# Both heads of a pair at once in neighbourhood attention: 64-row score matmuls, 64-column value matmuls

**Trace summary.** How to read it: one execution, slowest core, us unless ns; L and a number is a source line. 1 busy time by engine, 2 the same in 40 slices (tenths; PEclk the granted TensorE clock), 3 DMA queues, 4 the chain that set the end, 5 groups by cost and what they waited for, 6 DMA issues and landing times.

```text
span 1429.8 us, 26346 instructions
## 1 busy us (share of the span) xinstructions
PE 1379.2 (96%) x10442; PEld 1296.1 (91%) x10442; DVE 819.1 (57%) x1743; ACT 681.5 (48%) x1500; POOL 226.4 (16%) x191
## 2 busy tenths in 40 slices
PE   5999999999999999999999998999999999999998
PEld 4898989899899989899978887999999999999998
DVE  6466655656665655756455544756866423766422
ACT  4453736455363636455365554345655312555311
POOL 1020110202020020200211321000244102444100
PEclk8999999999999999999999999999999999999999
DMA  9542333232332333133434221542133322422232
GB/s 312 195 134 73 106 112 91 83 111 79 93 110 87 106 93 109 40 105 88 136 127 125 65 61 45 192 124 59 45 82 81 88 75 60 114 78 75 82 89 67
DMA packets 202305, 142.92 MB, mean 100 GB/s; under 512 B 9488, under 2 KB 187960, under 8 KB 201928
## 3 DMA queue, kind: packets, MB, share of 16 engines
q1 hardware_dynamic: 202183, 141.25, 33.2%
HBM read 125.19 MB, written 16.42 MB: 99 GB/s over the span
## 4 chain that ended last, share of the span: by engine, by line
PE 75%; DVE 11%; ACT 7%; issue 2%; DMA 2%; SPq 2%; DVEq 0%; ACTq 0%
PE ps L1172 23%; PE ps L1668 15%; PE ps L1705 11%; PE ps L1471 7%; PE ps L1398 2%; PE ps L1603 2%; PE ps L1567 1%; PE ps L1342 1%; DVE tri L2542 1%; PE ps L1405 1%; PE ps L1557 1%; PE ps L1246 1%; PE ps L1510 1%; PE ps L1417 1%; DVE tri L2583 1%
## 5 line engine op out<-in xcount | busy, mean ns | idle before, releaser
L1172 PE MATMUL ps<-hT_r,WAH_r 128*128 128x320 f32 x912 | 228.4, 331 | 5.6 <-ACT zs L2001 2.4
L1172 PE MATMUL ps<-xT_r,WAH_r 128*128 128x320 f32 x912 | 207.5, 309 | 0.0
L1172 PEld LDWEIGHTS ps<-hT_r,WAH_r 128*128 128x128 f32 x912 | 145.0, 189 | 24.8 <-issue 11.5
L1172 PEld LDWEIGHTS ps<-xT_r,WAH_r 128*128 128x128 f32 x912 | 152.6, 188 | 0.0
L1172 PE MATMUL ps<-hT_r,W_r 128*128 128x320 f32 x592 | 133.9, 309 | 0.0
L1705 PE MATMUL ps<-a_part,W_r 128*128 128x320 f32 x704 | 132.4, 310 | 0.4 <-DVE naT_r L2856 0.4
L3073 POOL TENSOR_TENSOR gm<-sqkq,dt 128x1280 f32<-128x1280 f32 x8 | 23.5, 2936 | 573.0 <-DVE Xc L2578 502.6
L1705 PEld LDWEIGHTS ps<-a_part,W_r 128*128 128x128 f32 x704 | 110.2, 188 | 0.6 <-DVE naT_r L2856 0.6
L1668 PE MATMUL ps<-t_big_r,W_r 128*128 128x320 f32 x380 | 107.2, 310 | 0.5 <-ACT naT L2245 0.5
L1668 PE MATMUL ps<-b_part,W_r 128*128 128x320 f32 x456 | 101.4, 309 | 1.4 <-DVE oT_r L2843 1.4
L1172 PEld LDWEIGHTS ps<-hT_r,W_r 128*128 128x128 f32 x592 | 99.1, 189 | 0.0
(11 more groups left out here) (438 smaller groups left out, 3344.3 us busy)
## 6 DMA issues: line engine op xcount, KB each, us to landing
oT<-in_ffn_w SPq DMA_DIRECT2D x44, 512.0 KB, 5.1
W<-in_w_in SPq DMA_DIRECT2D x36, 512.0 KB, 3.8
WAH<-in_w_ada SPq DMA_DIRECT2D x18, 1024.0 KB, 6.6
naT<-in_w_in SPq DMA_DIRECT2D x24, 512.0 KB, 4.0
oT<-in_ffn_w SPq DMA_DIRECT2D x16, 704.0 KB, 4.6
ext_dram<-naT SPq DMA_DIRECT2D x28, 320.0 KB, 3.9
GCB<-gc_dram SPq DMA_DIRECT2D x7, 640.0 KB, 4.4
W<-in_w_pa SPq DMA_DIRECT2D x8, 512.0 KB, 3.6
```

The costliest lines, as they stand in the source:

```text
L1172: m = e.matmul(ps[:, bank + b, 0:n], w[:, k, :], x[:, k, a:a + n], start=k == 0 and i == 0, stop=k == KD - 1 and i == 2, skip_group_check= ...
```

**Starting point.**

- time, median of 3 runs: 1432.13 us (1429.06 to 1433.52)
- profiled execution: 1431.7 us, span 1429.8 us
- TensorE matmul busy: 1379.2 us (96%)
- VectorE busy: 819.1 us (57%)
- ScalarE busy: 681.5 us (48%)
- GpSimd busy: 226.4 us (16%)
- mean granted TensorE clock: 0.991

**Reference program.**

```python
def na_context(q, k, v):
    logits = jnp.einsum('bqhd,bkhd->bhqk', q, k, preferred_element_type=jnp.float32)
    p = jax.nn.softmax(logits, axis=-1).astype(v.dtype)
    return jnp.einsum('bhqk,bkhd->bqhd', p, v).reshape(b, l, NA_W)

def na_latent(q, k, v, k_ctx, v_ctx, rpb):      # neighbourhood of 8 x 16 on an 8 x 64 grid, plus all context keys
    ...
    s_nb = jnp.einsum('bpcqhd,bpkcshd->bhpcqks', qb, kg, preferred_element_type=jnp.float32)
    bias = rpb[:, row_off[:, None, None, :, None], col_off[None, :, :, None, :]]
    s_nb = jnp.where(col_mask[:, :, None, :], s_nb + bias.astype(jnp.float32), -jnp.inf)
    s_ctx = jnp.einsum('bpcqhd,bjhd->bhpcqj', qb, k_ctx, preferred_element_type=jnp.float32)
    m = jnp.maximum(jnp.max(s_nb, axis=(-2, -1)), jnp.max(s_ctx, axis=-1))
    e_nb = jnp.exp(s_nb - m[..., None, None])
    e_ctx = jnp.exp(s_ctx - m[..., None])
    denom = jnp.sum(e_nb, axis=(-2, -1)) + jnp.sum(e_ctx, axis=-1)
    o = (jnp.einsum('bhpcqks,bpkcshd->bpcqhd', e_nb.astype(v.dtype), vg, preferred_element_type=jnp.float32)
         + jnp.einsum('bhpcqj,bjhd->bpcqhd', e_ctx.astype(v.dtype), v_ctx, preferred_element_type=jnp.float32))
    o = o / jnp.moveaxis(denom, 1, -1)[..., None]
```

**Modification.** The units are now ordered by pair, tile and head, so that two neighbouring units are the two heads of one tile. The queries are held once, without zeros. The scores of both heads are made together, each with a contraction over its own 64 rows, in two PSUM banks. The values of both heads are multiplied together, each into its own 64 rows of the output, alternating chunk by chunk; one copy takes both. GpSimd makes the bias tile by tile and head by head, and signals each.

```diff
-UNITS = [(p, hh, c) for p in range(KP) for hh in range(2) for c in range(NT)]
+UNITS = [(p, hh, c) for p in range(KP) for c in range(NT) for hh in range(2)]
...
-PE_NEXT = {0: "sums q", 1: "sums k", 2: "sums c", 3: "turn v", 4: "turn c", 8: "turn k"}
+PE_NEXT = {1: "sums q", 2: "sums k", 3: "sums c", 4: "turn v", 5: "turn c", 9: "turn k"}
...
-            def score(g):
+            def scores(j):
...
-                if g >= 2:
-                    wait(dve_na, f"-max {g - 2}")
-                q = qz[:, p % 2, hh, c * P:(c + 1) * P]
+                if j:
+                    wait(dve_na, f"-max {2 * j - 1}")
+                own = ckT[:, p % 2, :] if c < CT else kn[:, p % 2, LAT:TOK]
+                halves = [(hh, slice(64 * hh, 64 * hh + 64)) for hh in range(2)]
                 if tiles:
-                    keys = kn[:, p % 2, tiles[0] * P:(tiles[-1] + 1) * P]
-                    e.matmul(ps[:, g % 2, at:at + len(tiles) * P], q, keys, start=True, stop=True, skip_group_check=True)
-                own = ckT[:, p % 2, :] if c < CT else kn[:, p % 2, LAT:TOK]
-                m = e.matmul(ps[:, g % 2, 3 * P:4 * P], q, own, start=True, stop=True, skip_group_check=True)
-                pe_na.done(m, f"score {g}")
+                    for hh, r in halves:
+                        keys = kn[r, p % 2, tiles[0] * P:(tiles[-1] + 1) * P]
+                        e.matmul(ps[:, hh, at:at + len(tiles) * P], qn[r, p % 2, c * P:(c + 1) * P], keys, start=True, stop=True, skip_group_check=True)
+                for hh, r in halves:
+                    m = e.matmul(ps[:, hh, 3 * P:4 * P], qn[r, p % 2, c * P:(c + 1) * P], own[r, :], start=True, stop=True, skip_group_check=True)
+                pe_na.done(m, f"scores {j}")
...
-                for j, (b, t) in enumerate(chunks):
-                    m = e.matmul(ps[:, 4, 0:P], vrow_n[:, p % 2, t, :], PT[:, g % 2, b * P:(b + 1) * P],
-                                 start=j == 0, stop=j == len(chunks) - 1, skip_group_check=True)
-                pe_na.done(m, f"PV {g}")
+                wait(act_na, f"PT {2 * j + 1}")
+                for i, (b, t) in enumerate(chunks):
+                    for hh in range(2):
+                        r = slice(64 * hh, 64 * hh + 64)
+                        m = e.matmul(ps[r, 4, 0:P], vrow_n[:, p % 2, t, r], PT[:, hh, b * P:(b + 1) * P],
+                                     start=i == 0, stop=i == len(chunks) - 1, skip_group_check=True)
+                pe_na.done(m, f"PV {j}")
...
+            for j in range(PAIRS_OF_HEADS):
+                shared(4 * j)
+                turn_P(2 * j)
+                if j + 1 < PAIRS_OF_HEADS:
+                    scores(j + 1)
+                shared(4 * j + 1)
+                for_next_pair(2 * j)
+                turn_P(2 * j + 1)
+                shared(4 * j + 2)
+                values(j)
+                shared(4 * j + 3)
+                for_next_pair(2 * j + 1)
...
-                if g >= 2:
-                    out(g - 2)
+                if g >= 3 and g % 2:
+                    out(g // 2 - 1)
...
-                for hh in range(2):
-                    half = slice(64 * hh, 64 * hh + 64)
-                    m = e.scalar_tensor_tensor(qz[half, p % 2, hh, :], features(p)[half, 0, :], cols[half, GQ:GQ + 1], rows_[half, 0, :], ALU.mult, ALU.mult)
-                dve_na.done(m, f"qz {p}")
+                if p == 1:
+                    e.wait_ge(strip_e, NE * (H - 1) + NE_LAST + 1)
+                dve_na.done(e.scalar_tensor_tensor(qn[:, p % 2, :], features(p)[:, 0, :], cols[:, GQ:GQ + 1], rows_[:, 0, :], ALU.mult, ALU.mult), f"qz {p}")
...
-            def bias_of(p, hh):
-                e.wait_ge(ld_bias[hh], (p + 1) * (16 * ROWS))
+            def bias_of(p, c, hh):
+                if c == 0:
+                    e.wait_ge(ld_bias[hh], (p + 1) * (16 * ROWS))
                 if p:
-                    e.wait_ge(dve_na.sem, dve_na.after(f"-max {(p - 1) * NU + NT * (hh + 1) - 1}"))
+                    e.wait_ge(dve_na.sem, dve_na.after(f"-max {(p - 1) * NU + 2 * c + hh}"))
```

More of the change, by code:

```diff
@@ L181 @@
 NU = 2 * NT
-UNITS = [(p, hh, c) for p in range(KP) for hh in range(2) for c in range(NT)]
+UNITS = [(p, hh, c) for p in range(KP) for c in range(NT) for hh in range(2)]
 G = len(UNITS)
+PAIRS_OF_HEADS = G // 2
 def key_tiles(c):
@@ L227, in pe_na_steps @@
 def pe_na_steps():
[L228 to L231, removed]
+    names = ["sums q 0", "sums k 0", "sums c 0", "turn c 0", "turn v 0", "scores 0", "turn k 0"]
+    for j in range(PAIRS_OF_HEADS):
+        names += [f"turn P {2 * j}"] + ([f"scores {j + 1}"] if j + 1 < PAIRS_OF_HEADS else [])
+        names += [f"{name} {p}" for name, p in next_pair(PE_NEXT, 2 * j)]
+        names += [f"turn P {2 * j + 1}", f"PV {j}"]
+        names += [f"{name} {p}" for name, p in next_pair(PE_NEXT, 2 * j + 1)]
     return names
@@ L237, in act_na_steps @@
     for g in range(G + 1):
-        names += ([f"exp {g}"] if g < G else []) + ([f"out {g - 2}"] if g >= 2 else []) + ([f"PT {g - 1}"] if g else [])
+        names += ([f"exp {g}"] if g < G else []) + ([f"out {g // 2 - 1}"] if g >= 3 and g % 2 else []) + ([f"PT {g - 1}"] if g else [])
         names += [f"{name} {p}" for name, p in next_pair(ACT_NEXT, g)]
-    return names + [f"out {G - 1}"]
+    return names + [f"out {PAIRS_OF_HEADS - 1}"]
 def dve_na_steps():
@@ L466, in build @@
         zrow_done = sem("zrow_done")
-        qz_zero = sem("qz_zero")
         bm_zero = sem("bm_zero")
@@ L605, in build @@
         by_pair = WAf.rearrange("p (b c) -> p b c", b=2)
-        qz = by_pair[:, :, 0:2 * TOK].rearrange("p b (h c) -> p b h c", h=2)
+        qn = by_pair[:, :, 0:TOK]
         kn = by_pair[:, :, 2 * TOK:3 * TOK]
@@ L1023, in _ @@
                 if 1 <= p < KP - 1:
-                    e.wait_ge(pe_na.sem, pe_na.after(f"PV {p * NU - 1}"))
+                    e.wait_ge(pe_na.sem, pe_na.after(f"PV {p * NT - 1}"))
                     cv_in(p + 1)
@@ L1036, in _ @@
                     if p + 1 < KP:
-                        e.wait_ge(pool_na, 2 * p + s + 1)
+                        e.wait_ge(pool_na, 2 * CT * (p + 1) - 1 + s)
                         bias_in(p + 1, s)
@@ L1046, in _ @@
             e.wait_ge(st_S, 16 * 2 * H + 32)
-            e.wait_ge(act_na.sem, act_na.after(f"out {G - 1}"))
+            e.wait_ge(act_na.sem, act_na.after(f"out {PAIRS_OF_HEADS - 1}"))
             e.wait_ge(dve_na.sem, dve_na.after(f"P {G - 1}"))
-            e.wait_ge(pool_na, 2 * KP)
+            e.wait_ge(pool_na, 2 * CT * KP)
             e.wait_ge(pa_out, KD)
@@ L1497, in shared @@
                     pa_block(*PA_AT[slot])
-            def score(g):
-                p, hh, c = UNITS[g]
+            def scores(j):
+                p, _, c = UNITS[2 * j]
                 tiles, at, _ = key_tiles(c)
-                if g % NU == 0:
+                if j % NT == 0:
                     wait(dve_na, f"kn {p}")
                     wait(*((dve_na, f"c rows {p}") if p else (act_na, "c rows 0")))
-                if g >= 2:
-                    wait(dve_na, f"-max {g - 2}")
-                q = qz[:, p % 2, hh, c * P:(c + 1) * P]
+                if j:
+                    wait(dve_na, f"-max {2 * j - 1}")
+                own = ckT[:, p % 2, :] if c < CT else kn[:, p % 2, LAT:TOK]
+                halves = [(hh, slice(64 * hh, 64 * hh + 64)) for hh in range(2)]
                 if tiles:
-                    keys = kn[:, p % 2, tiles[0] * P:(tiles[-1] + 1) * P]
-                    e.matmul(ps[:, g % 2, at:at + len(tiles) * P], q, keys, start=True, stop=True, skip_group_check=True)
-                own = ckT[:, p % 2, :] if c < CT else kn[:, p % 2, LAT:TOK]
-                m = e.matmul(ps[:, g % 2, 3 * P:4 * P], q, own, start=True, stop=True, skip_group_check=True)
-                pe_na.done(m, f"score {g}")
+                    for hh, r in halves:
[4 more added lines that the diff above has]
+                pe_na.done(m, f"scores {j}")
             def turn_v(p):
@@ L1544, in _, with turn_P @@
             e.wait_ge(e_out, NE * (H - 1) + NE_LAST + 1)
-            score(0)
-            score(1)
+            scores(0)
             wait(act_na, "v rows 0")
             turn_k(0)
[L1549 to L1552, removed]
+            def turn_P(g):
+                tiles, at, _ = key_tiles(UNITS[g][2])
                 wait(dve_na, f"P {g}")
@@ L1555, in _, with values, for_next_pair @@
                     wait(act_na, f"PT {g - 2}")
-                for b, _ in chunks:
+                for b in [at // P + i for i in range(len(tiles))] + [3]:
                     m = e.transpose(ps[:, 2 + g % 2, b * P:(b + 1) * P], Sx[:, g % 2, b * P:(b + 1) * P], IDN)
                 pe_na.done(m, f"turn P {g}")
[L1559 to L1563, removed]
+            def values(j):
+                p, _, c = UNITS[2 * j]
+                tiles, at, _ = key_tiles(c)
```

(78 more changed lines are left out.)

**Effect.** New time over old: 1.0169, so slower.

The changed kernel takes 1454.2 us (median of 4 runs, 1452.14 to 1461.39) against 1431.3 us before (a fourth run is in this median): a ratio of 1.0169 with a 95% interval of 1.0136 to 1.0202. The profiled execution took 1461.39 us (span 1459.6 us), so it is the slowest of them, some 7 us over the median.

What follows compares the result with a forecast made beforehand. The prediction took the attention stage to be bound by TensorE, busy 66.3 of 70 us in its middle. Saving 30 less 12 for waits and 3 for array shape gave 15 us off 1432: 1417 us, range 1406 to 1428.

Steps and rivals of the forecast that it cites:

- 30 us, all of it on the path: Attention stage, TensorE: score and value matmuls, 70 us busy, would take 30 us less, all of it shortening the kernel.
- Half-array matmuls overlap, a pair for little more than one: Attention scores and values: two matmuls on different halves of the array would cost little more than one.
- 12 us of new waits: Attention stage: TensorE would lose 12 us waiting, mainly for odd units' probabilities, normalised behind the next pair's maximum on VectorE.
- 3 us for changes of array shape: Attention stage, TensorE: changing the array's shape would cost a guessed 3 us more, with no measured price.
- Biases come ready a pair ahead: Attention stage: biases made tile by tile would be ready a pair of heads ahead, as before; no cost counted.
- The strongest way to the other side: Attention stage: half tiles do not overlap for four-pass fp32, nothing saved, 12 us of waits: about 1444 us; slower given 0.06.

**Why the prediction was wrong: a moved table that the sum left out, and a saving sized at 30 us that was 16 to 17.**

**Main cause.** The change moved the steps that prepare the next pair of heads (sums of squares, turning values and context rows) one unit later on TensorE (the table PE_NEXT in the diff) and left VectorE's and ScalarE's steps in place. VectorE then stood 26.6 us (12.0 + 14.6) and ScalarE 18.3 us (14.1 + 4.2) in front of results that TensorE had not begun, with the next unit's softmax queued behind. With this one table put back the changed kernel took 1435.7 us instead of 1454.2 (ratio to the kernel before 1.0032 instead of 1.0169); with this table alone moved in the kernel before, that kernel rose from 1432.4 to 1446.4 us. The diff shows the table, but the prediction's sum has no term for it. This is the first step that failed, worth 18.5 of the 37 us between the forecast of 1417 us and the result.

**"30 us, all of it on the path": wrong, and the second step that failed.** Even with the table put back the kernel was 19 us above the forecast. The prediction added up the busy times of the score and value groups to 70 us, took half, and took off 5 us because such times overlap. They overlap far more: the groups of TensorE in the stage add up to 187 us in 131.2 us of busy time. With each instant counted once, scores and values took 52.5 us before the change, 36.1 us with the table put back, and 35.4 us with VectorE's and ScalarE's order changed too. So 16 to 17 us were saved. With 17 in place of 30 the prediction's own sum would have come to about 2 us off the old time, which is my estimate.

**Half-array matmuls overlap, a pair for little more than one: right for values, less so for scores.** In the kernel with the table put back and the queues reordered, values took 17.1 us instead of 28.2 and scores 18.2 instead of 24.3, each instant counted once; a pair thus cost 1.2 times what one cost before for values, and 1.5 times for scores, each at the clock it ran at. With the value matmuls of the two heads issued one head after the other, still 64 columns wide, their busy time was 36.6 us, against 34.3 us for 128 columns before and 18.2 us side by side. The Trainium skill, page "TensorEngine Tiling (Array Packing)", section Key Properties, says that different tiles can load weights and multiply in parallel; by that rule the two halves overlap, and the trace agrees.

**12 us of new waits: right, and then the moved table came on top.** VectorE's order puts the odd unit's normalisation behind the next pair's maximum. In the changed kernel with only the table put back, TensorE's idle time in the stage was 22.2 us against 10.2 before, 12.0 us more; its waits for probabilities went from 5.3 to 15.4 us, and those before the values from 1.3 to 3.8. With the table moved, idle time was 32.7 us. Reordering VectorE and ScalarE in the changed kernel, with nothing else changed, gave 1444.5 us, 0.85% back.

**3 us for changes of array shape: too small, by the trace.** From the end of the group ahead of it, a projection block takes 0.87 us behind a full-array matmul and 1.07 us behind a half-array group, as in this chain in time of the changed kernel (start, us, what; L1514 and L1516 are half-array scores, L1473 projection blocks, L1559 turns the probabilities on the full array, L1573 the half-array values):

```profile
818.36 0.63 PE ps L1514 x4
819.00 0.22 PE ps L1516 x4
819.22 1.07 PE ps L1473 x6
...
822.59 0.66 PE ps L1559 x4
823.24 0.87 PE ps L1473 x6
824.12 1.02 PE ps L1573 x16
```

With 20 groups of scores and 20 of values my estimate is at most 40 x 0.2 = 8 us; part of it is in the times of scores and values above, so it can't simply be added to them. The Trainium skill, page "TensorEngine Tiling (Array Packing)", section Key Properties, says that changing the tiling mode drains TensorE; that fits the 0.20 us, and no run here took the changes away alone.

**Not in the sum at all: the clock.** Behind pauses of TensorE its granted clock is at the lower of its two levels, 1.2 GHz instead of 2.4, for stretches. The same six matmuls of a projection block then take 1.90 us instead of 0.88, in an earlier part of the same chain; the granted clock was 0.50 from 760.5 to 762.5 us, and 1.00 from 772 to 774. Ahead of the first of these blocks TensorE had stood idle for 5.25 us up to 755.06, for a transfer, and then for VectorE.

```profile
760.16 0.43 PE ps L1516 x4
760.59 1.90 PE ps L1473 x6
...
772.05 0.66 PE ps L1559 x4
772.71 0.88 PE ps L1473 x6
```

It fell again at 785 us (0.50 up to 787.5), behind waits of 2.65 us for VectorE and 0.69 us for ScalarE. When the waits of the changed kernel were filled with idle matmuls, the clock of the stage rose from 0.87 to 0.94, so the pauses lower it. Two kernels with the same 877 records hint at the price: putting the table back cut idle time by 10.5 us and busy time by another 8.9 us, as the clock went from 0.87 to 0.93; moving the table in the kernel before added 10.6 us of idle and 7.9 us of busy time, as it went from 0.98 to 0.93. Not all of this need be the clock: when the queues were reordered too, busy time fell by another 3.2 us with the clock still at 0.93. The page "TensorE: Matmul & The Clock Gate" of the Trainium skill, in Part 1, says that the clock is throttled unless activity releases it, and the rows agree.

**Where the saving went.** With the table put back, scores and values took 16.4 us less, the other matmuls 10.2 us more (clock and array shape together) and idle time 12.0 us more, so the stage was some 6 us longer than before and the kernel took 1435.7 us. With the queues reordered too it was 17.1 us less, 7.7 and 6.5 us more: the stage was 3 us shorter, but it began 2.6 us later and the transfer behind it took 10.6 us instead of 7.7, and the kernel took 1433.4 us, ratio 1.0001.

**"Biases come ready a pair ahead": wrong, and without effect.** Interleaving the heads makes the second head's bias needed as the second unit of a pair, while its load still came half a pair later; VectorE waited 7.4 us for GpSimd. Issuing the loads earlier removed these waits and gave 1454.6 us, no gain: other waits ended last.

**The strongest way to the other side**, halves that don't overlap and about 1444 us, was not what made it slower.

**What to carry to other kernels.**

When steps of one engine are moved in a fixed schedule, their partners on the other engines have to move too: a consumer queued one unit too early blocks everything behind it on its engine, and this costs even when nothing is wrong with the new work. Before crediting a saving on the busiest engine, see that the busy times of its groups add up to the time it was busy; here they came to 187 us in 131, and 31 us less by these sums for scores and values (71 to 40) were 17 us with each instant counted once. Then ask which queue feeds it next: with everything repaired these 17 us moved the end by nothing. Pauses of TensorE can cost more than their length, since slower stretches follow them: in two pairs of runs here 7.9 and 8.9 us of busy time came or went with some 10.5 us of pauses.

**What the runs showed of the hardware that was not expected.**

- Two 64-column float32 value matmuls side by side cost little more than one of 128 columns: 16 records in 1.02 us, where 8 records of 128 columns took 0.89 us before. One alone saves nothing over 128 columns (36.6 us against 34.3 for all). Two score matmuls of 64 rows save less: all scores took 18.2 us instead of 24.3.
- A projection block took some 0.2 us more behind a half-array group than behind a full-array one (1.07 against 0.87 us).
- 98 added matmuls, 28.1 us busy, cost no time (1454.8 us against 1454.2) and raised the stage's clock from 0.87 to 0.94.
- The transfer that the stage waits for at its start took 7.0 and 7.1 us in the two profiled kernels with full-array matmuls, and 8.8 to 10.0 us in all seven with the changed stage. That is most of why the stage begins 2.6 us later in the kernel with both repairs (9.4 against 7.1 us).

Left open: why that transfer takes longer, and how the growth of the other matmuls (10.2 and 7.7 us with the table put back, without and with the queues reordered) divides between changes of array shape and the clock.
